# Start of a transformer layer: token tiles in groups of four, prompt tokens moved into the first attention head, second group and first rotary tables loaded without a wait

## The diff under test

Tiles go in groups of four (`QUADS`: own, own, other, other, then prompt). A block of 512 tokens by 128 channels fills one PSUM bank and is evicted by one instruction, on ScalarE or VectorE by `BLOCK_ENGINE`. The inverse root works on two tiles at once. The start stage handles 16 tiles and ten units of head 0 (z1, qr2 and v3 are new there); the four prompt tiles are normalised and transposed within the steps of head 0 (`x` units), which still has z2, v4 and the prompt units to do. The cached keys come last instead of first in the steps. The first eight token tiles and the first half of the rotary tables are loaded with no wait for a modulation block; the cached keys and values and the second head's weights are loaded behind all inverse roots of the start; the load and halving of the gate rows move back (halving from step 14 to step 60).

```diff
@@ -191,11 +195,9 @@
...
     st = Arena(nc, at_E, p2.cur)
-    t.XT = [st.alloc(f"XT{i}", [128, D]) for i in range(3)]
     sx = Arena(nc, at_QD, at_QD + 12 * KB)
-    t.XT += [sx.alloc(f"XT{i}", [128, D]) for i in range(3, 6)]
     sg = Arena(nc, at_gate, at_gate + 8 * KB)
-    t.XT += [sg.alloc(f"XT{i}", [128, D]) for i in range(6, 8)]
+    t.XT = [(sg if i in (3, 7) else st if i > 3 else sx).alloc(f"XT{i}", [128, D]) for i in range(NX)]
     sw = Arena(nc, at_oagT, at_oagT + 24 * KB)
...
     t.wm.append(Arena(nc, TOP - 8 * KB, TOP).alloc("wm3", [128, 8, 512], BF16))
@@ -380,22 +382,28 @@
...
+QUADS = (1, 2, 3, 4, 0)
+BLOCK_ENGINE = ("ADADADAD", "AADAAADA", "AADAAADA", "AADAADAD")
+START_UNITS = (("kr", 1), ("qr", 1), ("v", 1), ("z", 1), ("kr", 2), ("v", 2), ("qr", 2), ("kr", 3), ("v", 3), ("kr", 4))
+def block_count(e, q, kt):
+    return sum(BLOCK_ENGINE[x][y] == e for x in range(len(BLOCK_ENGINE)) for y in range(8) if 8 * x + y <= 8 * q + kt)
+def wait_block(eng, s, q, kt):
+    if BLOCK_ENGINE[q][kt] == "A":
+        eng.wait_ge(s.hT_a, block_count("A", q, kt))
+    else:
+        eng.wait_ge(s.hT_d, block_count("D", q, kt))
+def wait_quad(eng, s, q):
+    eng.wait_ge(s.hT_a, block_count("A", q, 7))
+    eng.wait_ge(s.hT_d, block_count("D", q, 7))
...
 def sp_start(nc, d, t, s):
@@ -404,19 +412,17 @@
     sp.dma_start(out=t.condT, in_=d.condT).then_inc(s.cond_ld, 16)
...
     for g in range(20):
-        if g == 2:
-            sp.wait_ge(s.wm_ld0, 16)
         if g == 4:
-            sp.wait_ge(s.wm_ld2, 16)
             sp.dma_start(out=t.ropeC[:, 0:1024], in_=d.ropeC[:, 0:1024]).then_inc(s.rope_ld0, 16)
...
         if g >= NX:
-            sp.wait_ge(s.x_tr, 4 * ((g - NX) // 2 + 1))
-        sp.dma_start(out=t.XT[g % NX], in_=d.xs[g * 128:(g + 1) * 128, :]).then_inc(ld[g % NX], 16)
-    sp.wait_ge(s.x_tr, 40)
+            sp.wait_ge(s.x_tr, 8 * (g // 4 - 1))
+        row = QUADS[g // 4] * 512 + g % 4 * 128
+        sp.dma_start(out=t.XT[g % NX], in_=d.xs[row:row + 128, :]).then_inc(ld[g % NX], 16)
+    sp.wait_ge(s.u_pe, U2[0, "x", 7] + 1)
     sp.dma_start(out=t.gate_bc, in_=d.bgrow).then_inc(s.row_ld, 16)
...
@@ -438,7 +444,7 @@
     pool.memset(t.epsm, MOD_EPS).then_inc(s.memset, 1)
...
     pool.memset(t.mhalf2, -0.5).then_inc(s.memset, 1)
-    pool.memset(t.zero1, 0.0).then_inc(s.memset, 1)
+    pool.memset(t.zero2, 0.0).then_inc(s.memset, 1)
     pool.memset(t.lnb, math.log(0.125)).then_inc(s.memset, 1)
...
     pool.memset(t.CDf, 1.0).then_inc(s.memset, 1)
@@ -447,34 +453,41 @@
         pool.memset(t.vS[i][:, :, 128:129], 1.0).then_inc(s.memset, 1)
...
+    root(nc, t, s, 0)
+    root(nc, t, s, 1)
+    root(nc, t, s, 2)
+    rope(nc, t, s, 0, "kr", 1)
+    root(nc, t, s, 3)
+    rope(nc, t, s, 0, "qr", 1)
+    root(nc, t, s, 4)
+    root(nc, t, s, 5)
+    rope(nc, t, s, 0, "kr", 2)
+    root(nc, t, s, 6)
+    rope(nc, t, s, 0, "qr", 2)
+    root(nc, t, s, 7)
     pool.dma_start(out=t.ckT, in_=d.ckT.rearrange("h p j -> p h j")).then_inc(s.ck_ld, 16)
...
                        in_=d.cv[j * 128:(j + 1) * 128, :].rearrange("p (h v) -> p h v", h=8)).then_inc(s.cv_ld, 16)
...
+    load_wa(nc, d, t, s, 1)
+    rope(nc, t, s, 0, "kr", 3)
+    rope(nc, t, s, 0, "kr", 4)
+def root(nc, t, s, p):
+    pool = nc.gpsimd
+    u = p % (NX // 2)
+    pool.wait_ge(s.ln_stat, 6 * p + 6)
+    if p >= NX // 2:
+        pool.wait_ge(s.xn, 2 * p + 2 - NX)
+    pool.tensor_tensor(out=t.rsl2[u], in0=t.var2[u], in1=t.epsm, op=ALU.add).then_inc(s.ln_rs, 1)
+    pool.wait_ge(s.ln_rs, 4 * p + 1)
+    pool.tensor_tensor(out=t.rsl2[u], in0=t.rsl2[u], in1=t.mhalf2, op=ALU.pow).then_inc(s.ln_rs, 1)
+    pool.wait_ge(s.ln_rs, 4 * p + 2)
+    pool.tensor_tensor(out=t.nbl2[u], in0=t.mean2[u], in1=t.rsl2[u], op=ALU.mult).then_inc(s.ln_rs, 1)
+    pool.wait_ge(s.ln_rs, 4 * p + 3)
+    pool.tensor_tensor(out=t.nbl2[u], in0=t.zero2, in1=t.nbl2[u], op=ALU.subtract).then_inc(s.ln_rs, 1)
...
 def load_gate(nc, d, t, s, hf):
@@ -496,52 +509,94 @@
     act.wait_ge(s.cond_ld, 16)
...
     for g in range(4):
-        norm(g)
+        norm(nc, t, s, g)
     act.wait_ge(s.modT, 2)
...
+    act_blocks(nc, t, s, 0)
+    for g in range(4, 8):
+        norm(nc, t, s, g)
+    silu_tanh(nc, t, s, 0, 1)
+    act_blocks(nc, t, s, 1)
+    for q in (2, 3):
+        for g in range(4 * q, 4 * q + 4):
+            norm(nc, t, s, g)
+        act_blocks(nc, t, s, q)
     act.wait_ge(s.lam, 2)
...
+def norm(nc, t, s, g):
+    u = g % NX
+    nc.scalar.wait_ge(s.ln_rs, 4 * (g // 2) + 4)
+    nc.scalar.activation(out=t.XT[u], in_=t.XT[u], func=AF.Identity, scale=t.rsl[u], bias=t.nbl[u]).then_inc(s.xn, 1)
+def act_blocks(nc, t, s, q):
+    act = nc.scalar
+    for kt in range(8):
+        if BLOCK_ENGINE[q][kt] == "A":
+            act.wait_ge(s.x_tr, 8 * q + kt + 1)
+            act.activation(out=hcols(t, kt, QUADS[q] * 512, 512), in_=t.PS[:, (8 * q + kt) % 6, :], func=AF.Identity,
+                           scale=t.scale1T[:, kt, 1:2], bias=t.shiftT[:, kt, 1:2]).then_inc(s.hT_a, 1)
+def dve_blocks(nc, t, s, q):
+    dve = nc.vector
+    for kt in range(8):
+        if BLOCK_ENGINE[q][kt] == "D":
+            dve.wait_ge(s.x_tr, 8 * q + kt + 1)
+            dve.tensor_scalar(out=hcols(t, kt, QUADS[q] * 512, 512), in0=t.PS[:, (8 * q + kt) % 6, :],
+                              scalar1=t.scale1T[:, kt, 1:2], scalar2=t.shiftT[:, kt, 1:2],
+                              op0=ALU.mult, op1=ALU.add).then_inc(s.hT_d, 1)
+def stats(nc, t, s, g):
+    dve = nc.vector
+    u = g % NX
+    dve.wait_ge((s.x_ld0, s.x_ld1, s.x_ld2, s.x_ld3, s.x_ld4, s.x_ld5, s.x_ld6, s.x_ld7)[u], 16 * (g // NX + 1))
+    for c in range(2):
+        dve.bn_stats(out=t.st6[u][:, c, :], in_=t.XT[u][:, c * 512:(c + 1) * 512]).then_inc(s.ln_stat, 1)
+    dve.wait_ge(s.ln_stat, 3 * g + 2)
+    if g >= NX:
+        dve.wait_ge(s.ln_rs, 4 * ((g - NX) // 2 + 1))
+    dve.bn_aggr(out=t.mv[u], in_=t.st6[u]).then_inc(s.ln_stat, 1)
 def pe_start(nc, d, t, s):
...
+    def block(q, kt, pair):
+        n = 8 * q + kt
+        if n >= 6 and pair == 0:
+            wait_block(pe, s, (n - 6) // 8, (n - 6) % 8)
+        for i in (2 * pair, 2 * pair + 1):
+            ins = pe.transpose(t.PS[:, n % 6, i * 128:(i + 1) * 128], t.XT[(4 * q + i) % NX][:, kt * 128:(kt + 1) * 128], t.ident)
+        if pair:
+            ins.then_inc(s.x_tr, 1)
+    def blocks(q):
+        for pair in range(2):
+            pe.wait_ge(s.xn, 4 * q + 2 * pair + 2)
+            for kt in range(6):
+                block(q, kt, pair)
+    def rest(q):
+        for kt in (6, 7):
+            block(q, kt, 0)
+            block(q, kt, 1)
+    def unit(kind, a):
+        wait_quad(pe, s, QUADS.index(a))
+        for x in range(PARTS):
+            unit_part(nc, t, s, 0, kind, a, x)
     pe.wait_ge(s.id_ld, 16)
-    for k in range(4):
-        turn(0, k)
+    blocks(0)
     pe.wait_ge(s.sil, 3)
...
         if j % 4 == 0:
@@ -549,19 +604,22 @@
         for kt in range(8):
...
                             rhs=t.silT[:, kt, :], start=(kt == 0), stop=(kt == 7))
-        if j in (7, 11):
-            turn(1, j // 4 - 1)
     ins.then_inc(s.mod_mm, 1)
...
+    rest(0)
+    for kind, a in START_UNITS[0:4]:
+        unit(kind, a)
+    blocks(1)
+    rest(1)
+    for kind, a in START_UNITS[4:6]:
+        unit(kind, a)
+    blocks(2)
+    rest(2)
+    for kind, a in START_UNITS[6:7]:
+        unit(kind, a)
+    blocks(3)
+    rest(3)
+    for kind, a in START_UNITS[7:10]:
+        unit(kind, a)
...
 def dve_start(nc, d, t, s):
@@ -571,18 +629,8 @@
     dve.wait_ge(s.sil, 2)
...
     for g in range(4):
-        stats(g)
+        stats(nc, t, s, g)
     dve.wait_ge(s.id_ld, 16)
...
     dve.wait_ge(s.sil, 3)
@@ -601,18 +649,31 @@
     dve.scalar_tensor_tensor(out=t.scale1T, in0=t.PS[:, 6, 16:32].rearrange("p (j c) -> p j c", c=2), scalar=1.0,
...
     dve.wait_ge(s.modT, 2)
...
+    dve_blocks(nc, t, s, 0)
+    stats(nc, t, s, 4)
+    stats(nc, t, s, 5)
+    unit_read(nc, t, s, 0, "kr", 1)
+    stats(nc, t, s, 6)
+    stats(nc, t, s, 7)
+    unit_read(nc, t, s, 0, "qr", 1)
+    unit_read(nc, t, s, 0, "v", 1)
+    stats(nc, t, s, 8)
+    unit_read(nc, t, s, 0, "z", 1)
+    dve_blocks(nc, t, s, 1)
+    stats(nc, t, s, 9)
+    unit_read(nc, t, s, 0, "kr", 2)
+    stats(nc, t, s, 10)
+    stats(nc, t, s, 11)
+    unit_read(nc, t, s, 0, "v", 2)
+    dve_blocks(nc, t, s, 2)
+    stats(nc, t, s, 12)
+    stats(nc, t, s, 13)
+    unit_read(nc, t, s, 0, "qr", 2)
+    stats(nc, t, s, 14)
+    stats(nc, t, s, 15)
+    dve_blocks(nc, t, s, 3)
+    for kind, a in START_UNITS[7:10]:
+        unit_read(nc, t, s, 0, kind, a)
     dve.wait_ge(s.lam_exp, 1)
...
     dve.wait_ge(s.lam, 5)
@@ -624,13 +685,20 @@
 PARTS = 8
...
 OWN_UNITS = (("v", 3), ("v", 4), ("z", 1), ("qr", 2), ("z", 2), ("k", 0), ("q", 0), ("v", 0), ("z", 0))
-FIRST_UNITS = ((), (("kr", 1), ("qr", 1), ("v", 1)), (("kr", 2), ("v", 2)), (("kr", 3),), (("kr", 4),))
-HEAD_UNITS = AHEAD_UNITS + OWN_UNITS
```

(76 more changed lines are left out.)

## The program it belongs to

```python
def _mixer_layer(x, cond, p, layer_idx, ctx):
    mod = silu(cond) @ p['w_mod'] + p['b_mod']
    shift, scale, gate = split(mod, 3)
    h = layernorm(x, MOD_EPS) * (1.0 + scale) + shift        # the change acts on this
    qa, ka, va, za, qr, kr, vr, zr = split(h @ p['w_in'])
    # latent tokens: rotary on qa and ka; keys = cached context keys + ka_rot
    lam = exp(sum(lp[0] * lp[1])) - exp(sum(lp[2] * lp[3])) + lam_init
    oa = rms(softmax(q1 k1^T) v - lam * softmax(q2 k2^T) v) * silu(za) @ p['w_pa']
    orr = layernorm(retention_fwd + retention_bwd) * silu(zr) @ p['w_pr']
    ga, gr = split(sigmoid(h @ p['w_gate'] + b_gate))
    y = layernorm(ALPHA * x + gate * ((ga * oa + gr * orr) @ p['w_out']))
```

## The kernel as it stood

| | us |
|---|---|
| median of 3 runs | 1086.84 |
| lowest, highest | 1086.12, 1122.65 |
| profiled execution, its time | 1085.62 |
| its span, slowest core | 1084.6 |

### Its profile

The page is one execution under the profiler, slowest core; times in us unless marked ns, Lnnn a source line. Parts: engine busy times, 40 slices in busy tenths (PEclk is TensorE's granted clock), DMA queues, the critical chain, the costliest instruction groups (busy, mean ns, idle before and its releaser), DMA issues.

```text
span 1084.6 us, 26708 instructions; the slowest of 8 cores (1079.0 to 1084.6 us)
## 1 busy us (share of the span) xinstructions
PE 959.1 (88%) x9360; PEld 641.6 (59%) x9360; DVE 572.6 (53%) x1497; ACT 549.8 (51%) x830; POOL 362.7 (33%) x519
## 2 busy tenths in 40 slices
PE   1266998999989999998999799999999899999995
PEld 1255656666666666666666487778877543444462
DVE  1376457455564645556464535555555521224788
ACT  1187584856656566665657446665566521121110
POOL 2246224142332515233352112222222277623332
PEclk9988899999999999999999999999999999999998
DMA  9996030020301102030243102222255046789963
GB/s 164 216 281 123 34 59 2 21 41 2 60 2 37 26 21 41 2 60 3 41 60 52 28 2 35 35 36 36 36 74 123 6 81 114 100 179 147 182 183 143
DMA packets 58176, 78.25 MB, mean 72 GB/s; under 512 B 5568, under 2 KB 48320, under 8 KB 57792
## 3 DMA queue, kind: packets, MB, share of 16 engines
q0 software_dynamic: 42640, 38.80, 26.0%
q1 hardware_dynamic: 13536, 37.30, 10.3%
q10 hardware_dynamic: 1872, 0.44, 0.3%
HBM read 103.80 MB, written 11.53 MB: 106 GB/s over the span
## 4 chain that ended last, share of the span: by engine, by line
PE 67%; DVE 11%; issue 8%; DMA 7%; ACT 5%; POOL 1%; DVEq 0%; SPq 0%; ACTq 0%; POOLq 0%
PE PS L1533 14%; PE PS L855 12%; PE PS L1236 10%; PE PS L789 10%; PE PS L834 6%; PE PS L786 4%; DMA s_wm<-w_mod 3%; PE PS L1579 3%; DMA s_XT<-xs 3%; PE PS L1241 3%; DVE s_on L1078 2%; DMA s_WG<-wg 1%; DVE s_rs L1019 1%; ACT s_onr L1348 1%; DVE s_oa L1049 1%
## 5 line engine op out<-in xcount | busy, mean ns | idle before, releaser
L908 ACT ACTIVATE s_E<-PS 128x1024 bf16<-128x1024 f32 x304 | 298.5, 1020 | 179.0 <-PE PS L834 170.1
L855 PE MATMUL PS<-s_vS,s_E 128*128 128x129 bf16 x2176 | 171.1, 221 | 3.8 <-DVE s_oa L1049 3.8
L855 PEld LDWEIGHTS PS<-s_vS,s_E 128*128 128x128 bf16 x2176 | 133.9, 98 | 56.8 <-issue 36.6
L789 PE MATMUL PS<-s_hTa,s_WA 128*128 128x512 bf16 x576 | 154.4, 381 | 0.5 <-ACT s_hTa L512 0.5
L1131 POOL TENSOR_TENSOR s_ss<-s_ss,s_eps 128x2 f32<-128x2 f32 x48 | 9.4, 196 | 261.7 <-DVE s_o L1053 261.7
L1533 PE MATMUL PS<-s_hTa,s_WG 128*128 128x512 bf16 (+1 forms) x416 | 90.7, 373 | 3.5 <-DMA s_WG<-wg 2.1
L834 PE MATMUL PS<-s_qT,s_kT 64*128 64x256 bf16 x1088 | 88.1, 273 | 3.5 <-ACT s_E L908 3.5
L1236 PE MATMUL PS<-s_WR,s_hTa 128*128 128x256 bf16 x768 | 89.9, 273 | 0.0
L1545 ACT ACTIVATE s_ta<-PS,s_bgTh 128x512 f32<-128x512 f32 (+1 forms) x26 | 17.0, 654 | 140.1 <-PE PS L1533 136.0
L1236 PEld LDWEIGHTS PS<-s_WR,s_hTa 128*128 128x128 bf16 x768 | 73.8, 98 | 7.8
L1101 POOL TENSOR_TENSOR s_rs<-s_rs,s_ropeS 128x512 f32<-128x512 f32 x48 | 60.7, 1265 | 36.3 <-DVE s_rs L1019 36.0
(11 more groups left out here) (182 smaller groups left out, 1741.0 us busy)
## 6 DMA issues: line engine op xcount, KB each, us to landing
s_WG<-wg POOLq DMA_DIRECT2D x16, 1024.0 KB, 11.3
s_XT<-xs SPq DMA_DIRECT2D x20, 512.0 KB, 13.1
s_WA<-wa POOLq DMA_DIRECT2D x8, 1024.0 KB, 11.1
s_WR<-wr POOLq DMA_DIRECT2D x8, 768.0 KB, 9.3
s_X<-xs SPq DMA_DIRECT2D x12, 512.0 KB, 6.9
y<-s_Z SPq DMA_DIRECT2D x11, 512.0 KB, 5.1
s_wm<-w_mod POOLq DMA_DIRECT2D x5, 1024.0 KB, 27.5
s_Z<-w_out SPq DMA_DIRECT2D x8, 512.0 KB, 5.9
```

Of the source, the lines that this page charges most:

```text
L789: ins = pe.matmul(PS[:, b, :], lhsT=W[:, x, c0:c0 + 128], rhs=hcols(t, x, a * 512, 512), start=(x == 0), stop=(x == 7))
L855: ins = pe.matmul(PS[:, 4 + qt, m * 256:m * 256 + 129], lhsT=E[:, m, j, qt * 128:(qt + 1) * 128], rhs=vap, start=(kp == 0 and j == 0 and m ...
L908: act.activation(out=t.E[gs % 3], in_=PS[:, b:b + 2, :].rearrange("p m (j q) -> p m j q", j=2), func=AF.Exp, scale=0.125).then_inc(s.ex, 1)
```

## Timing with the edit

The kernel now needs 2.6% more time.

The kernel takes 1116.12 us (median) against 1086.67 us for the kernel before: the ratio is 1.0256, with a 95% interval of 1.022 to 1.0292, so 29 us slower. The forecast was 1089 us.

The account below looks back on a forecast made before the run. DMA engines were taken to bound the kernel until about 85 us, then a pipeline from statistics to eviction, and TensorE from 110.58 us. Sum: 1086.8 + 3 (start) - 1.9 + 1 (head 0) = 1089 us, range 1078 to 1099.

Parts of the forecast that it names:

- 1 us of stall: Head 0: four normalisations (5.0 us) entering ScalarE's stream by step 7 were taken to add 1 us.
- the first prompt transpose near step 5: Head 0: the first transpose of a prompt tile was placed near step 5, with four normalisations by step 7.
- 1.9 us less TensorE work: Head 0: three units fewer (5.7 us) and 32 transposes more (3.8 us) were to save TensorE 1.9 us.
- where I said 3: Start stage: the first scores were to come near 113.5 us, 3 us late.
- the modulation near 50 us: Start stage: with the early loads the modulation was to be ready near 50 us instead of 49.00.
- the first scores near 113.5: End of the start stage: group three near 108 us, then three more units (5.7 us) before the first scores.
- the chain through VectorE, GpSimd and ScalarE replaces the DMA limit: Start stage: four tiles and 2 MB less were not to pay, as this chain becomes the limit.
- My strongest way to a slower end: Loads: hardware queue takes over its half, last modulation block lands 8 us later, kernel about 1098 us; no separate chance.

## Looking back

### Why the prediction was wrong

- **The main cause: late statistics of the prompt tiles in head 0.** Head 0 is the first 38 of 304 steps of attention, and each step has one exp on ScalarE. I gave the four prompt tiles' normalisation in head 0 a price of 1 us of stall, from 5.0 us of added ScalarE work. This term of the sum failed: the work cost 13 to 16 us. With only the place of this work changed, to the end of the start stage, the kernel took 1099.58 us instead of 1116.12 (1.0136 instead of 1.0256 times the kernel before); with the statistics and inverse roots alone moved there and the normalisations left among the exps it took 1102.93 us (1.0141). So 12 to 13 of the 29 us come from the statistics starting too late. On one core TensorE stood 5.0 us and 4.9 us in front of instructions that waited on this chain, and the granted clock over the first 16 steps was 0.81 where it had been 0.94 (1.00 is its level of 2.4 GHz, 0.5 that of 1.2 GHz); with the waits gone it was 0.94 again. I had added up busy time of ScalarE and not followed what each normalisation waits for: VectorE's statistics, which stood behind the last units' reads and, for tile 19, behind a tanh that ScalarE does behind the second normalisation. One late result held up the exps behind it, and the late exps held up the next statistics. I also had the first prompt transpose near step 5, while it waits for all four normalisations and the last of them stands at step 7: with the statistics early, TensorE still waited 1.8 us there.

By the Trainium skill, "PSUM — Partial Sum Buffer", section "Engine vs sequencer instructions", the queues of ScalarE, VectorE and GpSimd are strict FIFO. The trace agrees: the exp of step 3 started at 122.10 us, behind a normalisation that ended 4.97 us of idle time on ScalarE, and TensorE sat idle for the exp.

- **The saving in head 0 was real, but the sum lacked the rest.** I put head 0 at 1.9 us less TensorE work (three units fewer, 32 transposes more). The first 16 steps took 44.5 us instead of 26.8; on one core 13.5 us of the difference were idle time and 3.8 us slower work. With the prompt tiles wholly in the start stage these steps took 23.1 us and all of head 0 4.5 us less than before, so the three units moved out (projections of 512 tokens, which I put at 5.7 us) do shorten the head; it is the prompt work that lengthens it. Reading the prompt transposes is part of that: with the normalisations early, waits of 4.1 and 1.1 us on these evictions stayed, behind arithmetic on VectorE for the decay constants (of the retention stage) and at the end of a group of steps. With the decay constants moved later as well, the first was 2.2 us.

- **The start stage cost 6 us where I said 3.** I expected the modulation near 50 us, the first head's weights near 59, the second, third and fourth group of tiles near 78, 94 and 108, and the first scores near 113.5. One core shows the scale used from 52.78 us, the first unit at 57.97, the groups evicted by 75.1, 93.3 and 108.6 us and the first scores at 112.64 us, close to these numbers; but this core was the earliest of the eight at its first exp (113.1 us), and the median over the cores moved from 109.8 to 115.9 us. The reasoning that the chain through VectorE, GpSimd and ScalarE replaces the DMA limit held: on that core the DMA share from 60 to 80 us was 0.63 where it had been 1.11, and between 60 and 113 us TensorE stood 13.3 us in front of transposes that waited for a normalisation (16.1 us between 60 and 110 us in the kernel before). With the prompt tiles in the start too, so that both kernels do the same 20 tiles, the first exp came at 125.66 us against 109.84 and the kernel took 1099.19 us, 11 us over the kernel before on that chip. This is the second cause: the new start is itself slower, by 15.8 us at the first exp for three units more, of which head 0 gives back only 4.5 us. Moving the prompts out bought 9.7 us at the start (125.66 - 115.93) and paid 21.4 us in the first 16 steps (44.5 - 23.1).

- **The early loads were not the loss.** My strongest way to a slower end was that they delay the last modulation block by 8 us. They delayed the modulation by some 4 us, but with the loads held back as before the kernel took 1120.9 us, 5 us more by the medians: the first unit, which waits for the first head's weights, then started 7 us later. It was the wrong rival; in-order waits in head 0 were not on my list at any size that mattered.

- **What stays open.** Which part of the new start makes it slower was not separated. Steps 37 to 303 took 3.7 us more (444.6 against 440.9 us). 2.2 us of it lie at steps 37 to 76, of which 0.9 us at steps 60 to 76, where the halving of the gate rows went; the rest was not traced. The medians over the cores show 26.2 us up to the last exp, and the kernel's medians 29 us; no run isolated the rest.
